# A hybrid decoder block on TensorE: high and low parts interleaved, weight blocks spaced 4112 bytes, some columns read backwards

**Profiler page.** How to read it: one execution, slowest core, us unless ns; L and a number is a source line. 1 busy time by engine, 2 the same in 40 slices (tenths; PEclk the granted TensorE clock), 3 DMA queues, 4 the chain that set the end, 5 groups by cost and what they waited for, 6 DMA issues and landing times.

```text
span 2841.7 us, 37792 instructions
## 1 busy us (share of the span) xinstructions
PE 2819.0 (99%) x12830; PEld 2336.1 (82%) x12830; DVE 2144.9 (75%) x2497; ACT 1403.1 (49%) x1604; POOL 7.7 (0%) x22
## 2 busy tenths in 40 slices
PE   9999999999999999999999999999999999999998
PEld 7888888888888888888887888888888888888886
DVE  6666766666667769999998687786868677886886
ACT  6443444344434445555555454454545455554554
POOL 1000000000000000000000000000000000000000
PEclk9999999999999999999999999999999999999999
DMA  7555555555555656666666666666666666766665
GB/s 242 186 176 168 177 177 170 177 170 177 170 177 172 201 184 204 199 203 202 200 202 197 210 218 203 208 212 199 214 201 215 203 213 208 239 207 228 219 216 202
DMA packets 417715, 564.51 MB, mean 199 GB/s; under 512 B 25825, under 2 KB 288594, under 8 KB 417618
## 3 DMA queue, kind: packets, MB, share of 16 engines
q1 hardware_dynamic: 417618, 563.25, 62.5%
HBM read 555.28 MB, written 7.86 MB: 198 GB/s over the span
## 4 chain that ended last, share of the span: by engine, by line
PE 97%; DVE 2%; DMA 0%; DVEq 0%; ACT 0%; issue 0%; SPq 0%; ACTq 0%
PE PS L1487 16%; PE PS L1489 16%; PE PS L1488 16%; PE QL L1628 12%; PE QL L1630 12%; PE QL L1629 12%; PE PS L1628 3%; PE PS L1630 3%; PE PS L1629 3%; PE QL L1532 2%; PE QL L1509 0%; DMA RP<-in_w_in 0%; DVEq L805 0%; DVE QS L826 0%; DMA XS<-in_x 0%; PE QL L1473 0%
## 5 line engine op out<-in xcount | busy, mean ns | idle before, releaser
L826 DVE TENSOR_TENSOR QS<-RP,QS 128x1024 fp32r<-128x1024 f32 x516 | 628.5, 1224 | 478.5 <-ACT QS L504 463.2
L504 ACT ACTIVATE QS<-RP 128x1024 fp32r<-128x1024 f32 x484 | 513.1, 1061 | 737.1 <-PE PS L1489 708.7
L1487 PE MATMUL PS<-QS,U 128*128 128x512 f32 x1532 | 606.7, 396 | 1.4 <-DVE QS L826 1.4
L1489 PE MATMUL PS<-QS,U 128*128 128x512 f32 x1532 | 597.2, 390 | 0.0
L1488 PE MATMUL PS<-QS,U 128*128 128x512 f32 x1532 | 596.3, 389 | 0.0
L1628 PE MATMUL QL<-QS,U 128*128 128x512 f32 x1394 | 543.1, 390 | 0.0
L1630 PE MATMUL QL<-QS,U 128*128 128x512 f32 x1394 | 542.5, 389 | 0.0
L1629 PE MATMUL QL<-QS,U 128*128 128x512 f32 x1394 | 542.3, 389 | 0.0
L624 ACT ACTIVATE QS<-QF 128x1024 fp32r<-128x1024 f32 (+1 forms) x238 | 233.9, 991 | 336.9 <-DVE QF L1173 225.5
L1489 PEld LDWEIGHTS PS<-QS,U 128*128 128x128 f32 x1532 | 287.5, 188 | 61.0
L1487 PEld LDWEIGHTS PS<-QS,U 128*128 128x128 f32 x1532 | 287.8, 188 | 59.0 <-DVE QS L826 1.7
(11 more groups left out here) (277 smaller groups left out, 2873.9 us busy)
## 6 DMA issues: line engine op xcount, KB each, us to landing
RP<-in_w_in SPq DMA_DIRECT2D x1024, 256.0 KB
RP<-in_w_in SPq DMA_DIRECT2D x256, 512.0 KB
RP<-in_w_out SPq DMA_DIRECT2D x128, 512.0 KB
RP<-in_w_branch_a SPq DMA_DIRECT2D x64, 512.0 KB
RP<-in_w_branch_b SPq DMA_DIRECT2D x64, 512.0 KB
XR<-in_x SPq DMA_DIRECT2D x16, 256.0 KB, 4.2
XS<-in_x SPq DMA_DIRECT2D x7, 512.0 KB, 6.1
merged_rows<-GA SPq DMA_DIRECT2D x7, 512.0 KB, 6.0
```

The source lines that it names most:

```text
L504: act.activation(WS[s][:, :, 0:OW], RAW[s][:, :, :], ACT.Copy).then_inc(hi_ready, 1)
L826: dve.tensor_tensor(WS[s][:, :, OW:2 * OW], RAW[s][:, :, :], WS[s][:, :, 0:OW], ALU.subtract).then_inc(lo_ready, 1)
L1487: pe.matmul(bank, top, w[:, k, 0:OW], start=at_k == 0, stop=False)
L1489: op = pe.matmul(bank, low, w[:, k, 0:OW], start=False, stop=at_k == n_tiles - 1)
```

**Timings so far.**

| what | value |
|---|---|
| time of two executions, us | 2842.86, 2843.0 |
| span of the profiled execution, us | 2841.7 |
| PE busy (matmul), us, count | 2819.0, 12830 |
| PEld busy (weight load), us | 2336.1 |
| DVE busy, us | 2144.9 |
| ACT busy, us | 1403.1 |
| DMA, mean GB/s | 199 |
| share of PE in the chain that ended last | 97% |
| mean granted TensorE clock | 0.999 |

**Task.**

```python
u = rmsnorm(h, norm_w)                            # 256 x 4096
proj = u @ w_in                                   # the ten parts below, 24576 columns
a_q, a_f, a_i, a_g, c_b, c_c, c_h, c_g, g_a, g_b = split(proj)
y_a = rmsnorm(hgrn2_chunkwise(a_q, log_f, k, a_i), hgrn_norm_w) * silu(a_g)
y_b = c_b * causal_conv(c_c * c_h, conv_w) * silu(c_g)
z_a, z_b = y_a @ w_branch_a, y_b @ w_branch_b
merged = sigmoid(g_a + bias_a) * z_a + sigmoid(g_b + bias_b) * z_b
out = rmsnorm(h + merged @ w_out, final_norm_w)
```

**Patch.** U goes from `[K tile, high 256 | low 256]` to `[K tile, 256, (high, low)]`, so that a stationary operand steps over 8 bytes; all that write or read U follow. The blocks of QS go from 4096 to 4112 bytes apart, and the region behind them grows by 64 bytes. A plan may have the flag `back`; with it, the bank and both parts of the weight block are addressed from the last column to the first. Convolution iterations 1 and 3 of the five that use plans, and output part 2, have it. Y, SV and OX keep their layout.

```diff
+BLOCK_STEP = 2 * 512 + 4
-M_BYTES = 33 * 1024
+M_BYTES = 33 * 1024 + 64
-    def __init__(self, kinds, off=0):
+    def __init__(self, kinds, off=0, back=False):
         self.off = off % QRING
+        self.back = back
-CONV = [Plan(CONV_KINDS, n * Plan(CONV_KINDS).blocks) for n in range(CONVS)]
+CONV = [Plan(CONV_KINDS, n * Plan(CONV_KINDS).blocks, n % 2 == 1) for n in range(CONVS)]
-OUT_PLANS = {0: OUTPUT, 2: Plan(OUT_KINDS, 6), 3: Plan(OUT_KINDS, 6 + OUTPUT.blocks)}
+OUT_PLANS = {0: OUTPUT, 2: Plan(OUT_KINDS, 6, True), 3: Plan(OUT_KINDS, 6 + OUTPUT.blocks)}
-        region_m = region_w + RING * KC * 2 * OW * 4
+        region_m = region_w + RING * KC * BLOCK_STEP * 4
-        U = at("U", [P, KT, 2 * T], region_u, F32R)
+        U = at("U", [P, KT, T, 2], region_u, F32R)
-        QS = at("QS", [P, QRING, 2 * OW], region_w, F32R)
-        QF = at("QF", [P, QRING, 2 * OW], region_w)
+        QS = at("QS", [P, QRING, BLOCK_STEP], region_w, F32R)
+        QF = at("QF", [P, QRING, BLOCK_STEP], region_w)
-        region_v = region_m + (QRING - 2 * RING) * 2 * OW * 4
+        region_v = region_m + ((QRING - 2 * RING) * BLOCK_STEP * 4 + 31) // 32 * 32
...
-                    act.activation(U[:, k, 0:T], XB[k % len(XB)], ACT.Copy, scale=NW[:, k:k + 1]).then_inc(u_hi, 1)
+                    act.activation(U[:, k, :, 0], XB[k % len(XB)], ACT.Copy, scale=NW[:, k:k + 1]).then_inc(u_hi, 1)
...
-                    dve.scalar_tensor_tensor(U[:, k, T:2 * T], XB[k % len(XB)], NW[:, k:k + 1], U[:, k, 0:T],
+                    dve.scalar_tensor_tensor(U[:, k, :, 1], XB[k % len(XB)], NW[:, k:k + 1], U[:, k, :, 0],
                                              ALU.mult, ALU.subtract).then_inc(u_ready, 1)
...
+            def halves_of(k, b):
+
+                return U[:, k, b * P:(b + 1) * P, 0], U[:, k, b * P:(b + 1) * P, 1]
+
+            def halves_y(k, b):
+
+                return Y[:, k, b * P:(b + 1) * P], Y[:, k, T + b * P:T + (b + 1) * P]
...
-                        top, low = left[:, at_k, b * P:(b + 1) * P], left[:, at_k, T + b * P:T + (b + 1) * P]
+                        top, low = left(k_start + at_k, b)
...
-            def three(bank, top, low, q, start, stop):
+            def three(bank, top, low, q, start, stop, back=False):
 
                 w = QS[:, q % QRING, :]
+                if back:
+                    bank, high, rest = bank[:, ::-1], w[:, 0:OW][:, ::-1], w[:, OW:2 * OW][:, ::-1]
+                    pe.matmul(bank, top, high, start=start, stop=False)
+                    pe.matmul(bank, top, rest, start=False, stop=False)
+                    return pe.matmul(bank, low, high, start=False, stop=stop)
```

More of the change, by code:

```diff
@@ L548, in norm_hi @@
                 a = NORM_TILES * n
-                act.activation(U[:, a:a + NORM_TILES, 0:T], NT[n % 2][:, :, :], ACT.Copy).then_inc(u_norm_hi, 1)
+                act.activation(U[:, a:a + NORM_TILES, :, 0], NT[n % 2][:, :, :], ACT.Copy).then_inc(u_norm_hi, 1)
             def seven_hi(n_th, count, tmp, s1):
@@ L564, in branch @@
                     if last and slot == 11:
-                        seven_hi(0, N_SEVEN, XT, U[:, 0:C_SEVEN, P:T])
+                        seven_hi(0, N_SEVEN, XT, U[:, 0:C_SEVEN, P:T, 0])
                     if a is not None:
@@ L717, in turned_hi @@
                     k = 4 * TURNS[n] + 2 * j
-                    op = act.activation(U[:, k:k + 2, 0:T], pair(turn_banks(n)[j]), ACT.Copy)
+                    op = act.activation(U[:, k:k + 2, :, 0], pair(turn_banks(n)[j]), ACT.Copy)
                 op.then_inc(m_hi, 1)
@@ L869, in norm_scale @@
                 after()
-                dve.tensor_tensor(t, U[:, k, 0:T], U[:, k, T:2 * T], ALU.add)
+                dve.tensor_tensor(t, U[:, k, :, 0], U[:, k, :, 1], ALU.add)
                 after()
@@ L877, in norm_lo @@
                 dve.wait_ge(u_norm_hi, n + 1)
-                dve.tensor_tensor(U[:, k, T:2 * T], NT[n % 2][:, :, :], U[:, k, 0:T], ALU.subtract).then_inc(u_norm, 1)
+                dve.tensor_tensor(U[:, k, :, 1], NT[n % 2][:, :, :], U[:, k, :, 0], ALU.subtract).then_inc(u_norm, 1)
             def seven_sums(count, tmp):
@@ L883, in whole @@
                     cols = slice(b * P, (b + 1) * P)
-                    dve.tensor_tensor(dst, U[:, k:k + count, cols], U[:, k:k + count, T + b * P:T + (b + 1) * P], ALU.add)
+                    dve.tensor_tensor(dst, U[:, k:k + count, cols, 0], U[:, k:k + count, cols, 1], ALU.add)
                 x11, x21, x22 = [tmp[:, n, :, :] for n in range(3)]
@@ L1111, in branch @@
                     if last and slot == 12:
-                        seven_lo(0, N_SEVEN, XT, U[:, 0:C_SEVEN, P:T], U[:, 0:C_SEVEN, T + P:2 * T])
+                        seven_lo(0, N_SEVEN, XT, U[:, 0:C_SEVEN, P:T, 0], U[:, 0:C_SEVEN, P:T, 1])
                     if conv_of is not None and 2 <= slot < 5:
@@ L1287, in turned_lo @@
                     k = 4 * TURNS[n] + 2 * j
-                    op = dve.tensor_tensor(U[:, k:k + 2, T:2 * T], pair(turn_banks(n)[j]), U[:, k:k + 2, 0:T], ALU.subtract)
+                    op = dve.tensor_tensor(U[:, k:k + 2, :, 1], pair(turn_banks(n)[j]), U[:, k:k + 2, :, 0], ALU.subtract)
                 op.then_inc(m_ready, 1)
@@ L1477, in _, with product @@
                 turn_x(k)
-            def product(par, s, left, k0, n_tiles, halves=(0, 1)):
+            def halves_of(k, b):
+                return U[:, k, b * P:(b + 1) * P, 0], U[:, k, b * P:(b + 1) * P, 1]
+            def halves_y(k, b):
+                return Y[:, k, b * P:(b + 1) * P], Y[:, k, T + b * P:T + (b + 1) * P]
+            def product(par, s, left, k0, n_tiles, halves=(0, 1), k_start=0):
                 w = WS[s]
@@ L1498, in first_product @@
                     for part in range(2):
-                        cols = slice(part * T + b * P, part * T + (b + 1) * P)
-                        pe.matmul(PS[0][:, b, :], U[:, k, cols], w[:, k, 0:OW], start=k == 0 and part == 0, stop=False)
+                        pe.matmul(PS[0][:, b, :], halves_of(k, b)[part], w[:, k, 0:OW], start=k == 0 and part == 0, stop=False)
                 pe.wait_ge(lo_ready, 1)
                 for k, b in tiles:
-                    op = pe.matmul(PS[0][:, b, :], U[:, k, b * P:(b + 1) * P], w[:, k, OW:2 * OW], start=False, stop=False)
+                    op = pe.matmul(PS[0][:, b, :], halves_of(k, b)[0], w[:, k, OW:2 * OW], start=False, stop=False)
                 return op
@@ L1594, in group @@
                         pe.wait_ge(lo_ready, chunk0 + at_chunk + 1)
-                        product(par, at_chunk % RING, left[:, k_start:k_start + n_chunks * KC, :], c * KC,
-                                n_chunks * KC).then_inc(w_used, 1)
+                        product(par, at_chunk % RING, left, c * KC, n_chunks * KC, k_start=k_start).then_inc(w_used, 1)
                     between(at_chunk)
@@ L1614, in branch @@
                 for n in range(2):
-                    group(chunk0 + BRANCH * i, n * CD, CD, U, 0, n, group0 + 2 * i + n, between,
+                    group(chunk0 + BRANCH * i, n * CD, CD, halves_of, 0, n, group0 + 2 * i + n, between,
                           free=not first, with_x=first and n == 0, normed=norm and n == 1)
@@ L1630, in three @@
                 return pe.matmul(bank, low, w[:, 0:OW], start=False, stop=stop)
-            def halves_of(k, b):
-                return U[:, k, b * P:(b + 1) * P], U[:, k, T + b * P:T + (b + 1) * P]
             def summed(n, j):
@@ L1656, in plain @@
                         op = three(QL[:, 2 * g + b, :], *halves_of(j + KH * h, b), plan.off + n + 2 * h + g,
-                                   first and h == 0, final and h == 1)
+                                   first and h == 0, final and h == 1, plan.back)
                     if final and m == 1:
@@ L1673, in seven @@
                 pe.wait_ge(lo_ready, chunk + 1)
-                three(PS[0][:, 0, :], *halves_of(j, 0), n, start, stop).then_inc(block_used, 1)
+                three(PS[0][:, 0, :], *halves_of(j, 0), n, start, stop, plan.back).then_inc(block_used, 1)
                 pe.wait_ge(lo_ready, chunk + 2)
-                three(QL[:, 0, :], *summed(2, j), n + 1, False, False).then_inc(block_used, 1)
-                three(QL[:, 2, :], *halves_of(KH + j, 0), n + 2, False, False).then_inc(block_used, 1)
+                three(QL[:, 0, :], *summed(2, j), n + 1, False, False, plan.back).then_inc(block_used, 1)
+                three(QL[:, 2, :], *halves_of(KH + j, 0), n + 2, False, False, plan.back).then_inc(block_used, 1)
                 pe.wait_ge(t_ready, sums + (2 * n_th + 1))
-                three(PS[1][:, 1, :], *s1, n + 3, start, stop).then_inc(block_used, 1)
-                three(PS[1][:, 0, :], *summed(1, j), n + 4, start, stop).then_inc(block_used, 1)
+                three(PS[1][:, 1, :], *s1, n + 3, start, stop, plan.back).then_inc(block_used, 1)
```

(15 more changed lines are left out.)

**After the run.** The kernel now needs 2.3% more time.

| | before | after |
|---|---|---|
| time, us (median of two) | 2842.93 | 2907.89 |
| span of the profiled execution, us (its own time) | 2841.7 | 2906.8 (2908.5) |
| PE busy, us, count | 2819.0, 12830 | 2886.5, 12830 |
| PEld busy, us | 2336.1 | 2407.0 |
| DVE busy, us | 2144.9 | 2145.5 |

The ratio is 1.0229 (95% interval 1.02 to 1.0259). These are the lines of the page of the kernel after that answer to the earlier trace rows and to the table of before: totals, chain, and the costliest groups.

What follows compares the result with a forecast made beforehand. The prediction took TensorE to bound the kernel end to end, with matmuls 97% of the chain of waits. Its likeliest sum was 2843 plus 0 to 4 us, given as 2845 us, range 2830 to 2975.

Steps and rivals of the forecast that it cites:

- the class within 2%: Whole kernel: the time stays within 2% of before; chance 0.57, against 0.08 faster and 0.35 slower by over 2%.
- the likeliest sum of 0 to 4 us: Whole kernel: in the likeliest case the change adds 0 to 4 us to 2843 us.
- As long as the weight load stays below about 215 ns nothing moves.: 9390 matmuls with U: 188 ns loads at an 8-byte step stay hidden; beyond about 215 ns, each ns costs 9.4 us.
- "I see nothing in the rows that depends on" the 16 bytes.: Moving blocks lying 16 bytes further apart: no dependence seen in the trace rows, and no cost given.
- The reversal: half speed or free.: 1092 matmuls reading and accumulating backwards, now 248 us: half speed would cost 248 us, full speed nothing.
- The writes of U.: First stage, 32 ACT and 32 DVE strided writes: should add nothing; at most 8 us if a quarter slower.
- The way to the other side.: Matmuls with U: strided weight reads double a 14 ns collision with moving reads, 128 us, 2971 us; slower by over 2%, 0.35.
- The opposite: Matmul stream: interleaving removes the read collision, about 2720 us; held unlikely, chance of faster by over 2% 0.08.

**Why the prediction was right in its range and wrong in its likeliest case.**

The prediction gave 2845 us as the likeliest case and 2830 to 2975 as the range; the kernel took 2907.89 us against 2842.93. The range held. But the ratio is 1.0229 with an interval from 1.02, at or beyond the edge of the class within 2% that got the chance of 0.57, and the likeliest sum of 0 to 4 us stands against 65 measured. So it is the working that has to be judged.

**The cause.** Every 128x512 matmul takes longer in the stream, 232.8 ns instead of 227.0 from one start to the next, at the same granted clock of 0.999, and there are 11800 of them in a kernel whose chain of waits is TensorE for 97%. That is 68 us, of which 65 show at the end. Two parts of the change bring it, and each would have done so by itself: with the weight blocks 4112 bytes apart and nothing else the kernel took 2897.25 us (2843.31 before on the same chip), with U interleaved and nothing else 2901.00 us. With the reversed columns alone it took 2850.38 us. The three differences add to 118.7 us and the change cost 65: the costs don't add. A matmul on U that takes 233.4 ns with the interleaving alone takes 232.9 with all three parts.

**"As long as the weight load stays below about 215 ns nothing moves."** This step failed; it put the interleaving at nothing, and alone it cost 57.7 us, the biggest single miss. The load went from 188 to 193 ns, ended some 37 ns before it was needed, and the step still went from 227 to 233 ns for the matmuls with U, while those with Y, in the same kernel, stayed at 226.9. A matmul on the unchanged sums SV took 226.8 ns a step among its like and 230.1 with the weight load of U beside it. Room at the end of an overlapped load says nothing of what the load does to the matmul beside it.

**"I see nothing in the rows that depends on" the 16 bytes.** This failed by 54 us for the spacing alone; moving the ring by 16 bytes at the old spacing cost 50.3 us. Nothing in the rows of before could show it, because in the kernel before all blocks and all their stationary operands started at multiples of 512 bytes from the first tile. That a row doesn't show a dependence is no evidence where the row never varied the thing.

The Trainium skill, page Advanced Engine Details and Errata, section SBUF Cachelines, says that the SBUF has lines of 16 bytes and that at least two hits on a line are needed to absorb the access latency. If two are also enough, all three parts are free on the side of the SBUF, the on-chip memory that holds U and the ring: a step of 8 bytes hits each line twice, a shift of 16 bytes keeps the lines whole, and the reversed read has four hits on each. The runs show that they are not enough for TensorE's pair of reads: 193 instead of 188 ns for the weight load with a step of 8 bytes, and steps of 231 to 233 instead of 227 ns in all three cases (spacing, interleaving, reversal, each alone).

**The reversal: half speed or free.** The prediction named these two ends, 248 us or nothing. It was neither, but 6.6 ns a matmul, 7.1 us for the 1092 matmuls when done alone and about 1.6 us within the whole change.

**The writes of U.** The prediction had the strided writes of the first stage cost nothing. This held: the VectorE ones stayed at 477 to 483 ns, the ScalarE ones went from 476 to 486 ns, and the last of them started at 56 us as before. The larger ScalarE writes of the normalized U went from 1062 to 1150 ns, on an engine that has 0% of the chain.

**The way to the other side.** The prediction named a collision of the weight read with the moving read, which the strided load would double from 14 to 27 ns on the 9390 matmuls with U, and gave 2971 us. The direction was right, and the runs point to the same place; the size was over twice too big: 6.4 ns more on U with the interleaving alone, 57.7 us in place of 128. That the measured time fell into the range is in part luck: the upper end came from this path alone, which was too dear, and the spacing, which slows the matmuls on Y and SV too, was in neither end. This path got a chance of 0.35 where the sum was built as if its term were nil; half of it, 64 us, would have been the better middle between two cases that the rows could not tell apart. The opposite, that interleaving takes the 14 ns away, found no support.

**What is shown and what isn't.** Shown: which parts cost what, that it is time in the stream and not a wait, that neither the other engines nor the DMAs are needed for it (with the blocks 4112 bytes apart the step is 231.1 ns also where no DMA packet, or nothing on VectorE and ScalarE, is within 0.5 us), and that with U interleaved a matmul that is itself unchanged takes 3 ns longer when the weight load beside it is one of U. That it is the two reads of TensorE that hinder each other is argued. It fits that a change of either side slows the matmul, and that with 4112 bytes the step differs with the stationary half although the moving block is the same (the high-with-low matmul on ring block 0 and Y: 231 ns with the first half, 224 with the second, within 1 ns in the third and fourth pass through the ring of each of the first seven merge iterations).

A rule from relative place alone fell, since moving all tiles by the same 16 bytes took 2902.68 us. A rule from a boundary of at most 64 bytes on the moving side alone fell, since moving the ring by 64 bytes took 2864.24 us; there the sums SV, moved with the ring, kept 227.2 ns, while U and Y, left in place, went to 229. So both count, the relative place and something that a common shift of 16 bytes changes. Addresses alone don't settle a step either: with all tiles moved by 16 bytes the same matmuls on Y took 230.0 ns in the first merge iterations and 233.3 in later ones. A boundary larger than 64 bytes isn't excluded, and which addresses are quick, beyond the starts of before, stays open; a kernel that runs the moving stream without weight loads beside it was not tried.

**What to carry to other kernels.**

In a kernel that is one long stream of matmuls, a few ns on the step are the whole result: 5.8 ns here are 2.3%. Read the step from start to start, apart for each pair of operands, and compare it before and after any change of layout, padding or direction, even where weight loads look hidden. In such a stream, keep moving and stationary blocks contiguous, forward and at the starts that are known to run quickly, until a run of your own says otherwise; padding of 16 bytes cost 54 us here.

**What the runs showed of the hardware that was not expected.**

The quick stream is a state that it falls into. In the kernel before, after a gap ahead of the first merge group, the steps on Y were, from the first on (ns, from the start times in the trace):

```
307 229 234 235 225 230 236 229 232 231 227 226 227 227 226 227 227 226 227 227 226 227 ...
```

Ten uneven steps, and then 226, 227, 227 to the end of the group. With the blocks 4112 bytes apart the same stretch finds no even rhythm:

```
307 233 236 224 231 235 235 235 236 236 229 226 233 229 236 234 231 235 227 232 235 231 235 ...
```

It isn't random, though. After some 60 matmuls its steps on Y repeat within 1 ns every 48 matmuls, which is one pass through the eight blocks of the ring that this stage uses, six matmuls each. With the ring moved by 16 bytes, where all blocks start alike, the steps on Y repeat every four matmuls (234, 235, 230, 228), with the ring moved by 64 bytes every three (226, 229, 232). With the interleaving alone and with the reversal alone the steps of the changed matmuls settle at 233 (the spread of the reversed steps is under 1 ns). With all tiles moved by 16 bytes the steps on Y took turns of 231 and 229 in the first merge iteration and went at an even 233 from the fifth to the seventh. So there are at least two even rhythms, 227 and 233 ns, several short repeating ones, and uneven steps between 224 and 240 ns.

None reaches the 213 ns that the prediction gave 512 columns at 2.4 GHz. The Trainium skill, page TensorE: Matmul & The Clock Gate, section Back-to-back issue gap, gives 518 cycles for 512 columns, 216 ns, as the gap of matmuls taken by themselves, without a budget for weight loads; the best steady rhythm in these traces, with a weight load for each matmul, is 11 ns above it.
